# Shorter reciprocal-square-root chains on VectorE, one norm chain for four token blocks, and four PSUM banks for the second feed-forward product

### What does this kernel compute?

```python
h = rmsnorm(x, norm_mix_g)
z = h @ w_in                                  # q, k, v, forget gates, zu, zv
attn = forgetting_attention(q, k, v, log_f)   # causal, 8 heads of 128
gm = gelu(zu) * mix(layernorm(gelu(zv)))      # within chunks of 128 tokens
merged = concat(rmsnorm(attn), rmsnorm(gm))
x = x + merged @ w_out
h2 = rmsnorm(x, norm_ffn_g)
a = relu(h2 @ w_ff1)                          # 2048 -> 8192
x = x + (a * a) @ w_ff2                       # 8192 -> 2048
return rmsnorm(x, norm_final_g)
```

### What does the change do?

The reciprocal square root on VectorE (a first guess by integer arithmetic, then Newton steps) takes the number of steps as an argument: two instead of three in the norm ahead of the input projection and in the layer norm of the gated MLP. Where it works on one column, a step has three instructions instead of four. In `h2_norm` and `final_norm` the four blocks' Squares now come first, then one chain on four columns with three steps of four instructions, then the four scalings. FF2 rotates over four PSUM banks instead of two; two of these are also the transposes' banks.

```diff
-    def dve_rsqrt(dst, src, n, rkeys, wkey):
+    def dve_rsqrt(dst, src, n, rkeys, wkey, iters=3):
...
-        for _ in range(3):
-            P.op("dve", lambda e: e.tensor_tensor(out=tb, in0=dst, in1=dst, op=ALU.mult), reads=(wkey,), writes=(("rsB",),))
-            P.op("dve", lambda e: e.tensor_tensor(out=tb, in0=tb, in1=src, op=ALU.mult), reads=(("rsB",),) + tuple(rkeys), writes=(("rsB",),))
+        for _ in range(iters):
+            if n == 1:
+                P.op("dve", lambda e: e.scalar_tensor_tensor(out=tb, in0=dst, scalar=src, in1=dst, op0=ALU.mult, op1=ALU.mult),
+                     reads=(wkey,) + tuple(rkeys), writes=(("rsB",),))
+            else:
+                P.op("dve", lambda e: e.tensor_tensor(out=tb, in0=dst, in1=dst, op=ALU.mult), reads=(wkey,), writes=(("rsB",),))
+                P.op("dve", lambda e: e.tensor_tensor(out=tb, in0=tb, in1=src, op=ALU.mult), reads=(("rsB",),) + tuple(rkeys), writes=(("rsB",),))
...
-            dve_rsqrt(st4[:, 4 + b:5 + b], st4[:, b:b + 1], 1, (("st4", b),), ("st4r", b))
+            dve_rsqrt(st4[:, 4 + b:5 + b], st4[:, b:b + 1], 1, (("st4", b),), ("st4r", b), iters=2)
...
-            dve_rsqrt(bnag[:, 3:4], bnag[:, 2:3], 1, (("bnag", 2),), ("bnag", 3))
+            dve_rsqrt(bnag[:, 3:4], bnag[:, 2:3], 1, (("bnag", 2),), ("bnag", 3), iters=2)
...
-    PS_F2 = (6, 7)
+    PS_F2 = (6, 7, 4, 5)
     PS_T = (4, 5)
...
     def h2_norm(tt):
         x1 = x1b[tt % 2]
         for b in range(4):
-            xk = xk_of(tt, b)
             P.op("act", (lambda e, b=b: e.activation(out=junk2[:], in_=x1[:, b, :], func=AF.Square, accum_out=st8[:, b:b + 1])),
-                 reads=xk, writes=RJ + (("st8", b),))
...
-            dve_rsqrt(st8[:, 4 + b:5 + b], st8[:, b:b + 1], 1, (("st8", b),), ("st8r", b))
+                 reads=xk_of(tt, b), writes=RJ + (("st8", b),))
+        P.op("dve", (lambda e: e.tensor_scalar(out=st8[:, 0:4], in0=st8[:, 0:4], scalar1=1.0 / DM, scalar2=EPS, op0=ALU.mult, op1=ALU.add)),
+             reads=tuple(("st8", b) for b in range(4)), writes=(("st8m", 0),))
+        dve_rsqrt(st8[:, 4:8], st8[:, 0:4], 4, (("st8m", 0),), ("st8r", 0))
+        for b in range(4):
             P.op("dve", (lambda e, b=b: e.tensor_scalar(out=xnb2[b][:], in0=x1[:, b, :], scalar1=st8[:, 4 + b:5 + b], scalar2=None, op0=ALU.mult)),
...
-                bank = PS_F2[cc["f2"] % 2]
+                bank = PS_F2[cc["f2"] % 4]
...
         for b in range(4):
+            P.op("act", (lambda e, b=b: e.activation(out=junk2[:], in_=x1[:, b, :], func=AF.Square, accum_out=st8[:, 8 + b:9 + b])),
+                 reads=xk_of(tt, b), writes=RJ + (("st8", 8 + b),))
+        P.op("dve", (lambda e: e.tensor_scalar(out=st8[:, 8:12], in0=st8[:, 8:12], scalar1=1.0 / DM, scalar2=EPS, op0=ALU.mult, op1=ALU.add)),
+             reads=tuple(("st8", 8 + b) for b in range(4)), writes=(("st8m", 1),))
+        dve_rsqrt(st8[:, 12:16], st8[:, 8:12], 4, (("st8m", 1),), ("st8r", 1))
+        for b in range(4):
             oi = b % 2
...
```

More of the change, by code:

```diff
@@ L985, in h2_norm @@
         for b in range(4):
-            xk = xk_of(tt, b)
             P.op("act", (lambda e, b=b: e.activation(out=junk2[:], in_=x1[:, b, :], func=AF.Square, accum_out=st8[:, b:b + 1])),
-                 reads=xk, writes=RJ + (("st8", b),))
-            P.op("dve", (lambda e, b=b: e.tensor_scalar(out=st8[:, b:b + 1], in0=st8[:, b:b + 1], scalar1=1.0 / DM, scalar2=EPS, op0=ALU.mult, op1=ALU.add)),
-                 reads=(("st8", b),), writes=(("st8", b),))
-            dve_rsqrt(st8[:, 4 + b:5 + b], st8[:, b:b + 1], 1, (("st8", b),), ("st8r", b))
+                 reads=xk_of(tt, b), writes=RJ + (("st8", b),))
[3 more added lines that the diff above has]
+        for b in range(4):
             P.op("dve", (lambda e, b=b: e.tensor_scalar(out=xnb2[b][:], in0=x1[:, b, :], scalar1=st8[:, 4 + b:5 + b], scalar2=None, op0=ALU.mult)),
-                 reads=xk + (("st8r", b),), writes=XNK[b])
+                 reads=xk_of(tt, b) + (("st8r", 0),), writes=XNK[b])
     def h2_transposes():
@@ L1043, in final_norm @@
         for b in range(4):
-            oi = b % 2
[L1045 to L1050, removed]
+            P.op("act", (lambda e, b=b: e.activation(out=junk2[:], in_=x1[:, b, :], func=AF.Square, accum_out=st8[:, 8 + b:9 + b])),
[4 more added lines that the diff above has]
+        for b in range(4):
+            oi = b % 2
             P.op("dve", (lambda e, b=b, oi=oi: e.scalar_tensor_tensor(out=ost[oi][:], in0=x1[:, b, :], scalar=st8[:, 12 + b:13 + b], in1=gfin_b[:],
                                                                        op0=ALU.mult, op1=ALU.mult)),
-                 reads=xk + (("st8r", 8 + b), ("k", "gfin_b")), writes=OSK[oi])
+                 reads=xk_of(tt, b) + (("st8r", 1), ("k", "gfin_b")), writes=OSK[oi])
             P.dma("act", ost_ch[oi], (lambda e, oi=oi, r0=tok0 + b * 128: e.dma_start(out=out_d[r0:r0 + 128, :], in_=ost[oi][:])),
```

### What does the profiler show before the change?

One profiled execution on the slowest core, in us unless ns is written; L12 is line 12 of the kernel. 1 busy time (PEld: TensorE's weight loads), 2 busy tenths in 40 slices (PEclk: granted clock), 3 DMA queues, 4 the chain that ended last, 5 costly groups with the idle time before them and its releaser, 6 DMA issues.

```text
span 4536.7 us, 48575 instructions; the slowest of 8 cores (4468.4 to 4536.7 us)
## 1 busy us (share of the span) xinstructions
PE 3452.5 (76%) x16484; PEld 1538.2 (34%) x16484; DVE 1500.8 (33%) x3173; ACT 834.0 (18%) x1284; POOL 213.9 (5%) x176
## 2 busy tenths in 40 slices
PE   2466557626575648787859999789996999879996
PEld 1133223313232312222224444344443444334442
DVE  2123121404132157777742223422134122332222
ACT  0011010101110027777711000010000100011000
POOL 1000000000000022222100000000000000000000
PEclk9777778868787869999979999899998999989998
DMA  9999999999999931212063433354443534334442
GB/s 173 143 203 204 170 180 193 157 150 177 171 169 159 177 73 31 54 31 54 8 227 128 157 149 149 121 197 157 156 149 118 198 149 156 141 130 150 156 158 93
DMA packets 219217, 648.32 MB, mean 143 GB/s; under 512 B 58592, under 2 KB 177376, under 8 KB 184032
## 3 DMA queue, kind: packets, MB, share of 16 engines
q1 hardware_dynamic: 97072, 502.58, 33.4%
q0 software_dynamic: 98544, 100.70, 22.2%
q10 hardware_dynamic: 23360, 41.95, 2.9%
HBM read 695.56 MB, written 142.64 MB: 185 GB/s over the span
## 4 chain that ended last, share of the span: by engine, by line
PE 59%; DVE 11%; DMA 11%; another core or an unknown queue 9%; issue 5%; ACT 2%; POOL 1%; DVEq 1%; SPq 0%; ACTq 0%; POOLq 0%
PE ps L1032 19%; PE ps L1011 18%; PE ps L509 6%; DMA wring<-wb_in_v 3%; PE ps L520 3%; DMA xin<-x_ext 3%; PE ps L965 2%; PE ps L967 2%; PE ps L890 2%; DMA wring<-wb_in_u 2%; DVE Tb L843 2%; PE ps L809 2%; PE ps L891 2%; DVE hT L496 1%
## 5 line engine op out<-in xcount | busy, mean ns | idle before, releaser
L1011 PE MATMUL ps<-h2T,wring 128*128 128x512 bf16 x4096 | 902.7, 384 | 71.6 <-ACT rtmp L1015 56.5
L1032 PE MATMUL ps<-wring,aT 128*128 128x512 bf16 x4096 | 893.2, 381 | 49.1 <-DVE x L1036 49.1
L1011 PEld LDWEIGHTS ps<-h2T,wring 128*128 128x128 bf16 x4096 | 403.9, 99 | 568.2 <-issue 96.2
L1032 PEld LDWEIGHTS ps<-wring,aT 128*128 128x128 bf16 x4096 | 402.0, 98 | 537.8 <-issue 58.8
L509 PE MATMUL ps<-hT,wring 128*128 128x512 bf16 x2048 | 474.2, 396 | 84.9 <-DMA wring<-wb_in_q 40.6
L843 DVE SCALAR_TENSOR_TENSOR Tb<-ps,Fqb 128x512 f32<-128x512 f32 (+3 forms) x640 | 401.9, 651 | 117.2 <-PE ps L809 63.3
L520 PE MATMUL ps<-wring,hT 128*128 128x512 bf16 x1536 | 360.7, 398 | 83.9 <-DMA wring<-wb_in_v 74.1
L1017 DVE TENSOR_TENSOR aT<-rtmp 128x512 bf16<-128x512 f32 x256 | 176.7, 692 | 702.7 <-ACT rtmp L1015 702.7
L1036 DVE TENSOR_TENSOR x<-ps,x 128x512 f32<-128x512 f32 x256 | 176.8, 691 | 688.9 <-PE ps L1032 688.9
L1015 ACT ACTIVATE rtmp<-ps 128x512 f32<-128x512 f32 x256 | 152.5, 597 | 1208.5 <-PE ps L1011 1185.3
L876 ACT ACTIVATE Pb<-Tb,NEGF 128x512 bf16<-128x512 f32 (+3 forms) x512 | 322.6, 676 | 103.7 <-DVE Pb L879 46.1
(11 more groups left out here) (125 smaller groups left out, 1877.1 us busy)
## 6 DMA issues: line engine op xcount, KB each, us to landing
wring<-wb_ff SPq DMA_DIRECT2D x128, 2048.0 KB, 8.7
wb_ff<-w_ff POOLq DMA_DIRECT2D x32, 2048.0 KB, 248.0
wring<-wb_in_k SPq DMA_DIRECT2D x16, 2048.0 KB, 40.7
wring<-wb_in_v SPq DMA_DIRECT2D x16, 2048.0 KB, 32.9
wring<-wb_out SPq DMA_DIRECT2D x16, 2048.0 KB, 8.6
xin<-x_ext SPq DMA_DIRECT2D x16, 1024.0 KB, 20.5
xin<-x_own SPq DMA_DIRECT2D x16, 1024.0 KB, 37.1
wring<-wb_in_q SPq DMA_DIRECT2D x8, 2048.0 KB, 57.3
```

The costliest lines, as they stand in the source:

```text
L1011: ins = e.matmul(ps[bank][:], lhsT=slot[:, c, j * 128:(j + 1) * 128], rhs=h2T[:, c, :], start=(c == 0), stop=(c == KC - 1))
L1032: ins = e.matmul(ps[bank][:], lhsT=ab[:, c, b * 128:(b + 1) * 128], rhs=slot[:, c, 0:512], start=(c == 0), stop=(c == 15))
```

### How long did it take before?

| | us |
|---|---|
| median of the timed runs | 4496.95 (4491.8 to 4502.1) |
| the profiled execution's own time | 4538.28 |
| its span on the slowest core | 4536.7 |
| TensorE busy | 3452.5 (76%) |
| VectorE busy | 1500.8 (33%) |
| ScalarE busy | 834.0 (18%) |

### What did the forecast say?

TensorE was taken to bound the feed-forward stage, except for waits at the seams between token tiles. Savings of 49 + 9 + 51 + 15 + 15 = 139 us gave 4358 us, range 4325 to 4405 us.

### Did it help?

New time over old: 0.9709, so faster.

| | before | after |
|---|---|---|
| median of all timed runs, us | 4619.31 (10 runs, 4491.8 to 4989.91) | 4407.34 (11 runs, 4350.32 to 4820.94) |
| ratio of comparable runs | | 0.9709, 95% interval 0.9649 to 0.977 |
| profiled execution, us | 4538.28 | 4349.26 |
| span of the slowest core, us | 4536.7 | 4347.7 |

The kernel became faster by 2.9%, which is 131 us of 4496.95. The two medians can't be set against each other: in part of the runs of either kernel the cores of one die are granted a lower clock, between 0.78 and 0.85 in place of about 0.90, and the ratio leaves those runs out.

What follows compares the result with a forecast made beforehand.

Steps and rivals of the forecast that it cites:

- FF2's wait behind the norm: Feed-forward seams after the output projection: TensorE's 49.1 us in three waits for VectorE's norm should all go.
- The first norm and the end of the kernel: First tile's bare norm about 9 us shorter; the same norm chain at the kernel's end 15 us shorter.
- The wait for ScalarE behind the transposes: FF1 seams: with Squares ahead of stores, three waits totalling 56.5 us shrink by about 17 us each, 51 us.
- The projection stage: Layer-norm waits of 95.4 us lose 25 us through shorter chains; weight waits take back part, so 15 us counted.
- The lower clock: Feed-forward stage: TensorE without pauses granted a tenth lower clock, costing about 200 us, 4560 us; held unlikely, slower end 0.02.
- The terms of the last stage: Feed-forward stage and kernel end: 49 us FF2 waits, 9 first norm, 51 ScalarE waits, 15 at the end.

### Why was the prediction right in its mechanism and missed in its number?

The main cause of the gain is the shorter stay of VectorE and ScalarE in the two norms at the tile seams, where TensorE stood idle behind them. With the two norms changed alone, the last stage took 105.3 us less; with the four banks alone, 27.0 us less; with both and the projection stage's chains, 132.7 us less. The whole time fell to 0.9709 (0.9649 to 0.977), 131 us of 4497.

**FF2's wait behind the norm: right.** The prediction said that 49 us in three waits are the norm's 21 us on VectorE less the two FF2 groups that fit into two PSUM banks, and that all of it goes. It went to 0.2 us. Neither part would have done it: four banks alone left 28.3 us (9.5 a seam, two groups of 3.45 us less than 16.4), the shorter norm alone left 20.4 us (6.9 a seam), and together the norm ended 13.4 us behind the first FF2 matmul, against 13.8 us of FF2 to run; before, these were 22.8 and 6.9 us. The Trainium skill, in "PSUM — Partial Sum Buffer", section "Engine vs sequencer instructions", says that VectorE's queue is strictly first in, first out; the trace agrees: FF2's first sum is taken out of its bank at 3826.26 us, directly behind the norm, though it had been ready for some 10 us.

**The first norm and the end of the kernel: right.** 9 us were forecast for the first tile's norm, 9.4 were measured; 15 us at the end, 15.8 measured (39.2 to 23.4 us behind the last FF2). The reason given was also right: with the Squares moved ahead of the stores but four chains kept, the blocks followed each other at 6.3 us and not at 9.0, and the end took 31.0 us. The other half of the gain is the single chain.

**The wait for ScalarE behind the transposes: right cause, and the right size in part by luck.** The prediction let each Square start ahead of the stores, had the last scaled block begin 12 us behind the first in place of 27.3, and took 17 us off each of three waits, 51 us. The last block began 9.2 us behind the first, and the wait for ScalarE went from 56.5 us to less than 7 on every core. From the first transpose to the first FF2 matmul the three seams took 152.4, 152.3 and 144.3 us before and 136.8, 135.8 and 124.3 after (medians of the eight cores), 52.1 us less in all. But more was to be had at the first two seams. There the next wait took the place of the old one: the third FF1 weight piece stands in SyncE's queue behind the load of x, which waits for the final norm, and it landed 27.0 us after its issue where it had taken 20.4. With the load moved behind the first FF1 group the two seams took 124.5 and 124.6 us, 12.3 and 11.2 less, and the last stage was 23.5 us shorter. The prediction had no term for that wait, and none for the slower matmuls behind a pause, which worked the other way.

**A cost that was left out worked the other way.** The prediction counted a pause of TensorE at its length. Both pauses looked at, of 16.45 us here and of 6.9 us below, cost more, because the matmuls behind it ran at the lower clock. The kernel before, in windows around one pause (window, us, TensorE busy and its matmuls, granted clock, share of transfers, GB/s):

```profile
2843.10:2859.50 16.40, 0.00 (x0) 0.59 0.11 45
2859.50:2862.00 2.50, 2.48 (x6) 0.50 0.00 0
2862.00:2864.00 2.00, 2.00 (x8) 0.69 0.00 0
2864.00:2868.00 4.00, 4.00 (x20) 1.00 0.00 0
```

In the 2.50 us behind the idle time six matmuls ran at a granted clock of 0.50, which is 1.2 GHz, and from 2864.00 on twenty ran at 1.00, which is 2.4 GHz. That FF2 took 73.7 us from the first matmul to the transposes, against 55.25 us of the same one without a pause in the kernel after: 18.4 us more, of which the wait was 16.45. Removing the pause returned both, so the three FF2s became 56.0 us shorter (medians of the eight cores) where 49 were forecast. The Trainium skill, in "TensorE: Matmul & The Clock Gate", section "Wait — 56ns, not 53.3ns?", gives 426.7 ns from matmul to matmul at the lower clock and 215.7 at the higher for 512 columns; the trace agrees (55.25 us for 256 matmuls is 215.8 ns, and 2.5 us held six behind the pause).

**The projection stage: not borne out.** 15 us were forecast from shorter layer-norm chains. The wait for the layer norm fell as expected, 95.4 to 72.0 us, but the first attention matmul came at 1623.7, 1582.0 and 1591.9 us in the three profiled kernels with the old chains there, and at 1601.3, 1599.1 and 1578.2 us in the three with the new: means 1599 and 1593, with a spread of 46 us. No gain can be seen. TensorE's waits for transfers in the first 1700 us came to 407, 352 and 361 us with the old chains and to 393, 393 and 363 us with the new, a spread of more than twice the 24 us won. The projections ended 53 us earlier in the kernel after than in the kernel before (1581.6 to 1528.4 us), but with the four banks alone, and so with the old chains, they ended at 1524.7 us. An earlier end is not all won either: on one core of the kernel after, where they ended at 1504.4 us, the first attention matmul then waited 65.3 us for the queries' load,

```profile
PE ps L813 <- DMA QTh<-QTs: 65.3, 1, 65.3
```

while the transfers ran at 0.93 of their time between 1500 and 1600 us. The transfers, with the casts of the weights among them, are the likely bound up to there; neither that nor the shorter chains were tried on their own.

**The lower clock: the forecast's way to a slower end did not come.** The prediction feared that TensorE, with its pauses gone, would be granted a clock lower by a tenth in the feed-forward stage. From the first FF1 to the last FF2 the granted clock was 0.967 before and 0.987 after (medians of the eight cores of the profiled executions): it rose.

**The sum and the number: two steps failed.** The terms of the last stage were forecast at 124 us and came out at 132.7, most of the difference from the slower matmuls behind FF2's pauses. The first step that failed is the projection stage's term: 15 us were counted and none can be seen, since the whole time fell by 131 us (103 to 158 by the interval), no more than the last stage alone. The sum of 139 us, a ratio of 0.969, is still inside that interval. The second step that failed is the number that the sum was taken from. 4358 us was reckoned from the median of two runs, 4491.8 and 4502.1 us, whereas the ten runs of the kernel before have a median of 4619.31 and go up to 4989.91. The eleven runs of the kernel after have a median of 4407.34 (4350.32 to 4820.94), 2 us above the range of 4325 to 4405. The range covered the error of the waits and put the spread of the runs at nothing, without a reason; 131 us off the same two runs would be 4366 us, inside the range.

### What carries over to other kernels?

At a seam where one engine's in-order work delays another, put the length of that work beside what the waiting engine can do meanwhile: here VectorE was back 22.8 us after FF2 had begun, against 6.9 us of matmuls, and it took both a shorter norm and more banks to close the gap. A store in a compute engine's queue that waits for its data held back the work behind it (twelve Squares, 146.7 us in all, behind stores in ScalarE's queue), so issue it after work that doesn't need it; and look down the same seam for the next wait, since 11 to 12 us at each of two seams were left in a load placed ahead of the weights. Give a range for the time that includes the spread of the runs the baseline comes from.

### What was not expected of the hardware?

An instruction on four columns took VectorE hardly longer than on one. The kernel before, and then the kernel after:

```profile
2838.82 0.16 DVE L361 TENSOR_TENSOR rsB<-rsB,st 128x1 f32<-128x1 f32 x1
2839.09 0.15 DVE L362 TENSOR_SCALAR rsB<-rsB 128x1 f32<-128x1 f32 x1
...
2829.06 0.16 DVE L365 TENSOR_TENSOR rsB<-rsB,st 128x4 f32<-128x4 f32 x1
2829.33 0.17 DVE L366 TENSOR_SCALAR rsB<-rsB 128x4 f32<-128x4 f32 x1
```

The steps start 0.27 us apart on four columns and 0.26 to 0.27 on one, so one chain for four blocks saves three whole chains.

A pause of TensorE of 6.9 us, in the kernel with the two norms alone, still cost time beyond itself: the 129 matmuls behind it took 29.89 us, against 27.8 at 215.8 ns each.

```profile
2770.29 29.89 PE L1032 MATMUL ps<-wring,aT 128*128 128x512 bf16 x129 [6.92 <-DVE x L1036]
```
